# A two-layer encoder with a top-2 mixture of experts on one core: another order of TensorE's work inside an expert block, the last sums in other banks, dense groups begun bank by bank, and group norm's exponentials behind two softmax steps

## The chip, the cores and the metric

The kernel runs on one core of one Trainium2 chip, as one launch. The metric is the device time of the launch in microseconds. Three runs of the kernel before took 1605.06, 1605.08 and 1607.43 us, median 1605.08 us.

## The reference, cut to what matters

512 tokens of width 1024 go through two layers in fp32. Each layer is a mixer with a residual add, then a mixture of experts with a residual add; a last RMSNorm follows.

```
layer 0:  h = rmsnorm(x);  z = h @ w_in (1792 columns: q, k, v of attention, 2 x 512 of a convolution module)
          ya = softmax attention of 8 heads over 2 key heads, head size 64
          yb = silu(groupnorm(depthwise_conv31(a * sigmoid(gate))))        # 8 groups of 64 channels
          x += concat(ya, yb) @ w_out
layer 1:  x += differential_attention(rmsnorm(x)) @ w_out                  # 3072 columns of q, k, v
every layer: h = rmsnorm(x); a group of 4, then the best 2 of its 8 experts per token;
          x[token] += weight * ((silu(h @ w1[e]) * (h @ w3[e])) @ w2[e])   # w1, w3: 1024 x 512, w2: 512 x 1024
```

Each layer has 32 experts of three 2 MiB matrices, so that 192 MiB of expert weights are read per layer.

## The kernel before, in words

**Engines.** Each engine has its own program; semaphores order them. SyncE (SP) issues nearly all loads. TensorE works in order, VectorE (DVE) and ScalarE (ACT) too. PSUM has eight banks, `B[0]` to `B[7]`, of 512 fp32 per partition. fp32 products of the dense projections are made of three fp32r products each: every operand is split into a high part (ACT, `split_hi`, `mixer_input`) and the rest (DVE, `split_lo`, `mixer_input`).

**Dense groups.** `dense` (L372) computes 128 to 512 output columns for all 512 tokens in four banks, in eight steps k over the 1024 inputs: for each bank three matmuls. Groups 0 to 5 belong to layer 0, 6 to 13 to layer 1. The first group of a mixer (`dense(pe, 0, ..., s_lo, 4)` and `dense(pe, NB_L0, ..., s_lo, 4, KD)`) writes the banks in which the transposed rows lie. Before its step k = 0 it waits until four of those banks have been read by ACT and DVE (`first` = 4). In `mixer0` (L942 on ACT, L1208 on DVE) the four parts hi and lo of the input come first, and then, alternately, the split of one weight step and one more part of the input.

**Attention of layer 0.** After the convolution, TensorE forms the group norm's means and variances; ACT takes `Ln` of the four variance tiles (L990), then `Exp` of the four (L993, `s_gnr`), and then runs the softmax loop of 16 steps, two exponentials each (L1003). DVE multiplies by the result of L993 in its own steps n = 2 to 5 (L1290). TensorE may form the scores of step n + 1 when the exponentials of step n - 1 are done.

**Experts.** The router sorts the 1024 (token, expert) pairs into blocks of 32 slots, each block of one expert: 45 blocks in layer 0 and 50 in layer 1. The weights flow through a ring of ten 2 MiB pieces (`refill`, L520 on): a piece of `w1` is loaded anew when the down product (`s_g2`) of the last block of the expert four before is done, `w3` and `w2` when the first product (`s_g1`) of the expert three before is. One block b is this on TensorE (`expert`, L831):

1. the up product, 64 matmuls (L849) into `B[1]`, `s_g1`;
2. `token_sums(0)` (L812): 16 matmuls (L819) that spread the previous block's output `yhi` + `ylo` to tokens 0 to 255, in `B[4]` to `B[7]`; `s_sum`;
3. two transposes of the hidden rows `hh` (L858) into `B[2]`, once ACT's `sgate` (L1116) and DVE's `hh` (L1517) are done; `s_htr`. ACT copies them to `hT` (L1118);
4. `row_transposes()` (L809): two transposes of the gathered rows `xg` of block b + 1 into `B[0]`, `s_xtr`. It waits for the gather of these rows and lets POOL issue the gather for block b + 2 (L1613);
5. the down product, 32 matmuls (L866) into `B[3]`, `s_g2`;
6. `token_sums(1)`: tokens 256 to 511, in `B[4]` to `B[7]` again; so its q = 0 waits for two of DVE's adds of step 2's sums and its q = 2 for all four; `s_sumd`.

DVE, in order: `hh`; four adds of step 2's sums to `X` (L1511, `add_sums(0)`); `xT` from the transposed rows (L1504); `ylo` (L1524), once ACT has made `yhi` (L1123); four adds of step 6's sums. POOL rebuilds the selection matrix `Sm` (L1626) after step 6. After a layer's last block its output is still to be spread: `token_sums(0)`, four adds, `token_sums(1)` (each of its q waits for one of these adds, as both use `B[4]` to `B[7]`), four adds, and then the next RMSNorm.

Of the kernel before, what the change touches and what calls it, by code (L numbers as in the profile page):

```python
# [11 lines left out]
P = 128  # L12
T, D = 512, 1024
# [43 lines left out]
def build(nc, x, consts, params, bucket, norm_final, ev_w_in, ev_w_out, od_w_in, od_w_out, w1, w3, w2, out):  # L57
# [9 lines left out]
    with ctx:  # L67
# [304 lines left out]
        def dense(pe, G, hi, lo, after=None, chunk=None, first=0, base=0):  # L372


            _, whi, wlo = stage(G)
            w = groups[G][2]
            n_banks = w // P if G in FEATURE_MAJOR else TT
            if G >= 2:

                pe.wait_ge(s_gfree[G % 2], 4 * (G // 2 - (G >= NB_L0)))  # L380
            for k in range(KD):
                u = 8 * G + k
                pe.wait_ge(s_ulo, u + 1)
                if chunk:
                    pe.wait_ge(chunk, base + max(k + 1, first))
                for a in range(n_banks):
                    b = bank_of(G, a)[:, :]
                    t = slice(a * P, a * P + P)
                    for n, (wp, xp) in enumerate(((whi, hi), (wlo, hi), (whi, lo))):
                        if G in FEATURE_MAJOR:  # L390
                            lhsT, rhs = wp[:, u % 4, t], xp[:, k, :]
                        else:
                            lhsT, rhs = xp[:, k, t], wp[:, u % 4, 0:w]
                        last = pe.matmul(b, lhsT, rhs, start=(k == 0 and n == 0), stop=(k == KD - 1 and n == 2))  # L394
                    if k == KD - 1:
                        last.then_inc(s_gdone, 4 // n_banks)
                if k < KD - 1:
                    last.then_inc(s_used, 1)
                if after and k in after:
                    after[k]()  # L400
# [154 lines left out]
        def _(pe):  # L555
# [247 lines left out]
            def experts(l):  # L803
# [8 lines left out]
                def token_sums(half, waits):  # L812

                    for t in (2 * half, 2 * half + 1):
                        for part in (yhi, ylo):
                            for q in range(NQ):
                                if t % 2 == 0 and part is yhi and q in waits:
                                    pe.wait_ge(*waits[q])
                                last = pe.matmul(B[4 + q][:, t % 2 * DQ:t % 2 * DQ + DQ], Sm[q * SLOT:q * SLOT + SLOT, t * P:t * P + P],  # L819
                                                 part[q * SLOT:q * SLOT + SLOT, :], start=part is yhi, stop=part is ylo)  # L820
                    last.then_inc((s_sum, s_sumd)[half][l], 1)
# [6 lines left out]
                def expert(e, b0, i=0):  # L828
# [9 lines left out]
                    with pe.Fori(b0, b1) as b:  # L838
# [12 lines left out]
                        last.then_inc(s_g1[l], 1)  # L851
                        pe.wait_ge(s_ylo[l], b + 1)
# [7 lines left out]
                        pe.wait_ge(s_xg[l], 16 * b + 32)  # L860
                        row_transposes().then_inc(s_xtr[l], 1)
# [7 lines left out]
                        token_sums(1, {0: (s_add[l], 8 * b + 3), 2: (s_add[l], 8 * b + 5)})  # L869
# [14 lines left out]
                token_sums(0, {0: (s_add[l], 8 * tot + 1)})  # L884
                token_sums(1, {q: (s_mo[l], q + 1) for q in range(NQ)})
# [8 lines left out]
        def _(act):  # L894
# [47 lines left out]
            def mixer0():  # L942
                rms(0, lambda t: (s_x[t], 16))
                mixer_input(0, 0, hi0, range(4))
                for k in range(4):
                    splits(0, ks=(k,))
                    mixer_input(0, 0, hi0, (k + 4,))
# [43 lines left out]
                for c in range(4):  # L991
                    act.wait_ge(s_grs, c + 1)
                    act.activation(hpad[:, c, 0:T], hpad[:, c, 0:T], ACT.Exp, scale=-0.5).then_inc(s_gnr, 1)  # L993

                N = A_HEADS // 2 * TT
                for n in range(N + 3):
                    if n < N:
                        act.wait_ge(s_nmx[0], n + 1)
                        for o in range(2):
                            if n >= 2:  # L1000
# [3 lines left out]
                                           accum_out=ssum[:, i:i + 1]).then_inc(s_exp[0], 1)  # L1004
                    m = n - 2
# [131 lines left out]
        def _(dve):  # L1137
# [70 lines left out]
            def mixer0():  # L1208
                normalise(0)
                dve.wait_ge(s_par, 16)  # L1210
                mixer_input(0, 0, hi0, lo0, range(4))
                for k in range(4):
                    splits(0, ks=(k,))
                    mixer_input(0, 0, hi0, lo0, (k + 4,))
# [65 lines left out]
                for n in range(N):  # L1280
# [6 lines left out]
                    if 2 <= n < 6:  # L1287
                        c = n - 2
# [96 lines left out]
            def router(l):  # L1385
# [105 lines left out]
                for j in range(2):  # L1491
                    (link if j else count)(dve.tensor_tensor(wgt[:, :, j], lohi[:, :, j], eid[:, :, j], ALU.add))
                dve.tensor_tensor(blkv[:, :, :], blksel[:, :, :], bcast(wgt[:, :, :].rearrange("p t j -> p (t j)"), NBLK + 1), ALU.mult
                                  ).then_inc(s_vsel, 1)
                dve.wait_ge(s_vidx, l + 1)
                dve.tensor_copy(tg[:, :, 1], B[6][:, 0:NBLK + 1]).then_inc(s_gate, 1)

            def experts(l):
                tot = dve.snap(dve.value_load(blkI[0:1, NE:NE + 1], min_val=NE, max_val=NBLK))
# [7 lines left out]
                def add_sums(half, signal):  # L1507

                    for q in range(NQ):
                        xq = X[:, 2 * half:2 * half + 2, q * DQ:q * DQ + DQ]  # L1510
                        dve.tensor_tensor(xq, B[4 + q][:, :].rearrange("p (t c) -> p t c", t=2), xq, ALU.add).then_inc(signal, 1)  # L1511

                dve.wait_ge(s_xtr[l], 2)
                rows()
                with dve.Fori(0, tot) as b:
# [13 lines left out]
                add_sums(0, s_mo[l])  # L1529
# [9 lines left out]
            for l in range(DEPTH):  # L1539
                (mixer0, mixer1)[l]()  # L1540
                router(l)
                experts(l)
# [197 lines left out]
```

## Time and profile before

| | |
|---|---|
| median of 3 runs | 1605.08 us |
| the profiled execution | 1604.94 us |
| its span, first to last instruction | 1603.1 us |
| mean granted TensorE clock | 0.934 of full speed |
| busy: PE / DVE / ACT / POOL | 82% / 57% / 31% / 22% |
| HBM read | 451.68 MB, 286 GB/s over the span |

Busy shares are means over very different stages: the mixer of layer 0 runs until about 280 us, its experts until about 749 us, the mixer of layer 1 until about 1078 us and its experts until about 1591 us. The profile's page gives the shares; the trace behind it tells for each instruction when it began, how long it took, what its engine sat idle for before it, and what released it.

### The profile page before, as it was taken

The page shows a single profiled execution, that of the slowest core. Times are in us where ns is not written, and L with a number is a line of the kernel's source. Part 1 is how long each engine was busy: PE and PEld are TensorE (multiplying, and loading weights), DVE is VectorE, ACT ScalarE, POOL GpSimd, SP SyncE. Part 2 cuts the span into 40 slices and gives each one's busy share as a digit, 9 for nine tenths or more (in the row PEclk, how much of TensorE's full clock was granted, in tenths as well). Part 3 has the DMA queues.
Part 4 walks back from the last instruction along what each step waited for, and adds up shares of the span by engine and source line. Part 5 has one row for each costly group of instructions (what it writes and reads, how often), then busy time and mean ns, then how long its engine had stood idle before and what let it go on. Part 6 is the DMA issues. An engine that isn't in the chain of part 4 may idle for free.

```text
span 1603.1 us, 40553 instructions
## 1 busy us (share of the span) xinstructions
PE 1310.2 (82%) x16382; PEld 851.7 (53%) x16383; DVE 918.9 (57%) x1864; ACT 504.7 (31%) x927; POOL 351.3 (22%) x443
## 2 busy tenths in 40 slices
PE   7998995887886787686999899958858987579884
PEld 5874584554443444355888445845525554335553
DVE  5434735566564656367223797356636765437676
ACT  4516743222221222124222586222212222113222
POOL 4020002333232323132000001023313332213332
PEclk9999997999998989798999999969989999889997
DMA  4313047999999999992323111679999499997972
GB/s 167 106 55 139 2 184 266 393 427 426 429 427 428 428 426 428 429 409 98 102 82 103 50 47 42 274 294 416 428 428 427 170 428 428 426 430 318 426 292 92
DMA packets 60224, 455.66 MB, mean 284 GB/s; under 512 B 6100, under 2 KB 7696, under 8 KB 26816
## 3 DMA queue, kind: packets, MB, share of 16 engines
q1 hardware_dynamic: 53712, 439.01, 66.6%
q0 software_dynamic: 4656, 8.41, 1.4%
q10 hardware_dynamic: 1728, 6.29, 1.0%
q8 instruction: 109, 1.79, 0.4%
q14 instruction: 19, 0.16, 0.0%
HBM read 451.68 MB, written 6.32 MB: 286 GB/s over the span
## 4 chain that ended last, share of the span: by engine, by line
PE 51%; DMA 32%; DVE 7%; issue 5%; ACT 3%; POOL 1%; POOLq 0%; DVEq 0%; SPq 0%; ACTq 0%
DMA wu<-in_w 21%; PE bank L394 18%; PE bank L849 13%; DMA xg<-hn_dram,icol 10%; PE bank L866 5%; PE bank L819 2%; PE bank L628 2%; PE bank L809 2%; PE bank L712 1%; DVE hh L1517 1%; PE bank L724 1%; ACT sgate L1116 1%; PE bank L572 1%; PE bank L858 1%; DVE Pm L1365 1%
## 5 line engine op out<-in xcount | busy, mean ns | idle before, releaser
L849 PE MATMUL bank<-wu,xT 128*32 128x256 f32 x6080 | 387.0, 411 | 137.2 <-DMA wu<-in_w 74.5
L1511 DVE TENSOR_TENSOR X<-bank,X 128x512 f32<-128x512 f32 x776 | 481.0, 682 | 7.8 <-PE bank L819 4.8
L849 PEld LDWEIGHTS bank<-wu,xT 128*32 128x32 f32 x6080 | 207.9, 118 | 289.1 <-issue 191.8
L866 PE MATMUL bank<-wd,hT 128*32 128x256 f32 x3040 | 187.1, 386 | 5.8
L1517 DVE TENSOR_TENSOR hh<-bank,sgate 64x256 f32<-64x256 f32 x95 | 40.4, 426 | 242.3 <-ACT sgate L1116 242.3
L1626 POOL TENSOR_SCALAR Sm<-CT,tgc 128x512 fp32r<-128x512 f32 x95 | 149.5, 1573 | 56.2 <-PE bank L819 56.2
L361 DVE TENSOR_TENSOR wlo<-raw,whi 128x512 fp32r<-128x512 f32 (+1 forms) x112 | 77.9, 706 | 133.5 <-ACT whi L353 133.4
L1116 ACT ACTIVATE sgate<-bank 64x256 f32<-64x256 f32 x95 | 35.8, 377 | 369.2 <-PE bank L849 369.2
L1610 POOL COPY icol<-idxI 128x1 uint32 (+1 forms) x97 | 18.0, 185 | 573.9 <-PE bank L809 546.9
L866 PEld LDWEIGHTS bank<-wd,hT 128*32 128x32 f32 x3040 | 102.8, 110 | 64.2 <-issue 27.0
L1123 ACT ACTIVATE yhi<-bank,tgc 128x256 fp32r<-128x256 f32 x95 | 45.0, 474 | 288.6 <-PE bank L819 288.6
L819 PE MATMUL bank<-yhi,Sm 32*128 32x256 f32 x1552 | 126.5, 331 | 8.8 <-DVE X L1511 8.7
L1524 DVE SCALAR_TENSOR_TENSOR ylo<-bank,tgc,yhi 128x256 fp32r<-128x256 f32 x95 | 46.0, 484 | 139.1 <-ACT yhi L1123 139.1
L819 PEld LDWEIGHTS bank<-yhi,Sm 32*128 32x128 f32 x1552 | 77.2, 184 | 90.6 <-DVE X L1511 54.0
L1613 POOL DMA_INDIRECT xg<-hn_dram,icol x97 | 107.8, 1111 | 74.3 <-POOL icol L1610 74.3
L1116 ACT ACT_TABLE_LOAD x95 | 121.9, 1283 | 1.7
L353 ACT ACTIVATE whi<-raw 128x512 fp32r<-128x512 f32 (+1 forms) x112 | 67.8, 615 | 154.6 <-PE bank L394 148.0
L819 PE MATMUL bank<-ylo,Sm 32*128 32x256 f32 x1552 | 102.9, 278 | 0.0
L394 PE MATMUL bank<-whi,hi 128*128 128x512 f32 x224 | 89.6, 400 | 3.5 <-DVE wlo L361 3.5
L394 PE MATMUL bank<-whi,lo 128*128 128x512 f32 x224 | 87.4, 390 | 0.0
L394 PE MATMUL bank<-wlo,hi 128*128 128x512 f32 x224 | 87.3, 390 | 0.0
L394 PE MATMUL bank<-hi,whi 128*128 128x512 f32 x208 | 81.6, 392 | 2.6 <-DVE lo L1165 2.6
(223 smaller groups left out, 1651.5 us busy)
## 6 DMA issues: line engine op xcount, KB each, us to landing
wu<-in_w SPq DMA_DIRECT2D x124, 2048.0 KB, 31.4
wd<-in_w SPq DMA_DIRECT2D x64, 2048.0 KB, 33.4
raw<-in_od_w_in SPq DMA_DIRECT2D x12, 1024.0 KB, 4.9
wu<-in_w SPq DMA_DIRECT2D x8, 1024.0 KB, 15.8
raw<-in_ev_w_in SPq DMA_DIRECT2D x6, 1024.0 KB, 5.2
raw<-in_ev_w_out SPq DMA_DIRECT2D x4, 1024.0 KB, 7.8
hn_dram<-HN ACTq DMA_DIRECT2D x8, 512.0 KB, 5.9
raw<-in_od_w_out SPq DMA_DIRECT2D x4, 1024.0 KB, 9.5
```

Of the source, the lines that this page charges most:

```text
L353: act.activation(chunked(whi[:, u % 4, 0:w], G, False), chunked(raw[:, c % 2, k % 4, 0:w], G, True), ACT.Copy).then_inc(s_uhi, 1)
L361: dve.tensor_tensor(chunked(wlo[:, u % 4, 0:w], G, False), chunked(raw[:, c % 2, k % 4, 0:w], G, True), chunked(whi[:, u % 4, 0:w].bitcast ...
L394: last = pe.matmul(b, lhsT, rhs, start=(k == 0 and n == 0), stop=(k == KD - 1 and n == 2))
L819: last = pe.matmul(B[4 + q][:, t % 2 * DQ:t % 2 * DQ + DQ], Sm[q * SLOT:q * SLOT + SLOT, t * P:t * P + P], part[q * SLOT:q * SLOT + SLOT, ...
L849: last = pe.matmul(B[1][q * SLOT:q * SLOT + SLOT, 0:HH], xT[:, k, :], WU[slot_of(e, q // 2)][:, k, q % 2 * HH:q % 2 * HH + HH], start=k == ...
L866: last = pe.matmul(B[3][q * SLOT:q * SLOT + SLOT, 0:DQ], hT[:, k, :], WD[slot_of(e, 2)][:, k, q * DQ:q * DQ + DQ], start=k == 0, stop=k == ...
L1116: act.activation(sgate[2 * SLOT:P, :], B[1][0:2 * SLOT, 0:HH], ACT.Silu).then_inc(s_sg[l], 1)
L1511: dve.tensor_tensor(xq, B[4 + q][:, :].rearrange("p (t c) -> p t c", t=2), xq, ALU.add).then_inc(signal, 1)
L1517: dve.tensor_tensor(hh[:, :].rearrange("q (a p) -> q a p", a=2), B[1][2 * SLOT:P, 0:HH].rearrange("q (p a) -> q a p", a=2), sgate[2 * SLOT ...
L1524: dve.scalar_tensor_tensor(out=ylo[:, :], in0=B[3][:, 0:DQ], scalar=tgc[:, 1:2], in1=yhi[:, :].bitcast(F32), op0=ALU.mult, op1=ALU.subtrac ...
L1613: pool.indirect_dma_start(out=xg[:, :], out_offset=None, in_=hn_dram[l].rearrange("t (q c) -> (t q) c", q=NQ), in_offset=bass.IndirectOffs ...
L1626: pool.tensor_scalar(Sm[:, :], iotaT, tgc[:, 0:1], None, ALU.is_equal).then_inc(s_sel1[l], 1)
```

## The change

Five edits.

1. In a block TensorE does the row transposes right after the up product, ahead of the sums. `token_sums` now does one tile t of 128 tokens (8 matmuls): tile 0 after the row transposes, tile 1 after the transposes of `hh`, tiles 2 and 3 after the down product. `s_sum` is signalled with tile 1, `s_sumd` with tile 3. The waits of tile 2 are those that `token_sums(1)` had.
2. After the last block, tiles 0 and 1 go to `B[0]` to `B[3]` (`bank=0`), and no longer wait for the adds of the last block; tiles 2 and 3 stay in `B[4]` to `B[7]`.
3. The first dense group of a mixer waits at k = 0 before each bank for that bank alone; ACT and DVE split the first weight step ahead of the first four parts of the input, and the others follow alternately.
4. ACT does the four `Exp` of the group norm after softmax step n = 1; DVE multiplies in steps 4 to 7.
5. DVE reads the number of blocks in `router`, before it waits for the weights' table, not at the start of `experts`.

```diff
@@ dense
-                if chunk:
+                if chunk and (k or not first):
                     pe.wait_ge(chunk, base + max(k + 1, first))
                 for a in range(n_banks):
+                    if chunk and first and k == 0:
+                        pe.wait_ge(chunk, base + a + 1)
@@ token_sums
+                def token_sums(t, waits=(), bank=4):
+                    for part in (yhi, ylo):
+                        for q in range(NQ):
+                            if part is yhi and q in waits:
+                                pe.wait_ge(*waits[q])
+                            last = pe.matmul(B[bank + q][:, t % 2 * DQ:t % 2 * DQ + DQ], Sm[q * SLOT:q * SLOT + SLOT, t * P:t * P + P],
+                                             part[q * SLOT:q * SLOT + SLOT, :], start=part is yhi, stop=part is ylo)
+                    if t % 2:
+                        last.then_inc((s_sum, s_sumd)[t // 2][l], 1)
@@ expert, TensorE
                         last.then_inc(s_g1[l], 1)
+                        pe.wait_ge(s_xg[l], 16 * b + 32)
+                        row_transposes().then_inc(s_xtr[l], 1)
                         pe.wait_ge(s_ylo[l], b + 1)
                         pe.wait_ge(s_sel1[l], b + 1)
                         token_sums(0, {0: (s_add[l], 8 * b + 1)})
...
                         last.then_inc(s_htr[l], 1)
-                        pe.wait_ge(s_xg[l], 16 * b + 32)
-                        row_transposes().then_inc(s_xtr[l], 1)
+                        token_sums(1)
                         wait_piece(2)
...
                         last.then_inc(s_g2[l], 1)
-                        token_sums(1, {0: (s_add[l], 8 * b + 3), 2: (s_add[l], 8 * b + 5)})
+                        token_sums(2, {0: (s_add[l], 8 * b + 3), 2: (s_add[l], 8 * b + 5)})
+                        token_sums(3)
@@ after the last block, TensorE (DVE: add_sums(0, s_mo[l], bank=0))
-                token_sums(0, {0: (s_add[l], 8 * tot + 1)})
-                token_sums(1, {q: (s_mo[l], q + 1) for q in range(NQ)})
+                pe.wait_ge(s_xT[l], tot + 1)
+                token_sums(0, bank=0)
+                token_sums(1, bank=0)
+                token_sums(2, {0: (s_add[l], 8 * tot + 1)})
+                token_sums(3)
@@ mixer0, ACT (DVE alike)
+                splits(0, ks=(0,))
                 mixer_input(0, 0, hi0, range(4))
-                for k in range(4):
+                for k in range(1, 4):
                     splits(0, ks=(k,))
-                    mixer_input(0, 0, hi0, (k + 4,))
+                    mixer_input(0, 0, hi0, (k + 3,))
+                mixer_input(0, 0, hi0, (7,))
@@ mixer0, ACT: the four Exp of L993 stand in the softmax loop
+                    if n == 1:
+                        for c in range(4):
+                            act.wait_ge(s_grs, c + 1)
+                            act.activation(hpad[:, c, 0:T], hpad[:, c, 0:T], ACT.Exp, scale=-0.5).then_inc(s_gnr, 1)
@@ mixer0, DVE
-                    if 2 <= n < 6:
-                        c = n - 2
+                    if 4 <= n < 8:
+                        c = n - 4
```

## Rows read from the trace of the kernel before

**Rows 1.** The page's chain of work that ended last, share of the span by line

```profile
DMA wu<-in_w 21%; PE bank L394 18%; PE bank L849 13%; DMA xg<-hn_dram,icol 10%; PE bank L866 5%; PE bank L819 2%; PE bank L628 2%; PE bank L809 2%; PE bank L712 1%; DVE hh L1517 1%; PE bank L724 1%; ACT sgate L1116 1%; PE bank L572 1%; PE bank L858 1%; DVE Pm L1365 1%
```

**Rows 2.** One block in the timeline: start us, us, engine, line, operation, count, [idle before]

```profile
301.18 3.66 PE L849 MATMUL bank<-wu,xT 128*32 128x256 f32 x64 [0.76 <-issue]
...
305.31 0.43 DVE L1517 TENSOR_TENSOR hh<-bank,sgate 64x256 f32<-64x256 f32 x1 [1.41 <-ACT sgate L1116]
305.77 2.48 DVE L1511 TENSOR_TENSOR X<-bank,X 128x512 f32<-128x512 f32 x4
...
306.12 0.44 PE L809 MATMUL bank<-CT,xg 128*128 128x128 f32 x2
...
306.64 1.93 PE L866 MATMUL bank<-wd,hT 128*32 128x256 f32 x32
...
308.51 0.39 PE L819 MATMUL bank<-yhi,Sm 32*128 32x256 f32 x4
...
308.97 0.28 PE L819 MATMUL bank<-ylo,Sm 32*128 32x256 f32 x4
...
309.90 3.66 PE L849 MATMUL bank<-wu,xT 128*32 128x256 f32 x64 [0.65 <-issue]
```

**Rows 3.** L849 in three stretches: us, PE and PEld busy (x matmuls), clock, DMA, GB/s

```profile
676.40:735.20 58.80, 28.23 (x448) 15.54 (x448) 0.95 0.78 329
1200.80:1274.00 73.20, 34.44 (x576) 19.03 (x576) 0.98 0.71 298
1433.30:1576.00 142.70, 63.59 (x1088) 35.53 (x1088) 0.99 0.79 327
```

**Rows 4.** TensorE idle before the row transposes (L809), same stretches in turn: us, times

```profile
  DMA xg<-hn_dram,icol: 0.7, 2
```
```profile
  DMA xg<-hn_dram,icol: 2.1, 3
```
```profile
  DMA xg<-hn_dram,icol: 3.1, 6
```

**Rows 5.** GB/s that the DMA engines moved, 1240 to 1280 us, slices of 1 us

```profile
GB/s 434 414 418 426 434 434 442 451 430 397 254 197 82 0 33 98 0 0 0 0 0 0 94 0 0 0 0 0 0 0 13 0 0 0 0 279 279 393 377 459
```

**Rows 6.** The chain in order of time: start us, us, what (last wait for weights)

```profile
1393.88 39.41 DMA wu<-in_w
```

**Rows 7.** Timeline after the last block, layer 0, then layer 1

```profile
738.89 1.57 POOL L1626 TENSOR_SCALAR Sm<-CT,tgc 128x512 fp32r<-128x512 f32 x1 [6.59 <-PE bank L819]
...
739.68 2.47 DVE L1511 TENSOR_TENSOR X<-bank,X 128x512 f32<-128x512 f32 x4
...
746.80 2.48 DVE L1511 TENSOR_TENSOR X<-bank,X 128x512 f32<-128x512 f32 x4 [1.31 <-PE bank L819]
```
```profile
1580.48 2.47 DVE L1511 TENSOR_TENSOR X<-bank,X 128x512 f32<-128x512 f32 x4
...
1588.09 2.48 DVE L1511 TENSOR_TENSOR X<-bank,X 128x512 f32<-128x512 f32 x4 [1.31 <-PE bank L819]
```

**Rows 8.** Timeline, start of layer 0's first dense group

```profile
3.59 1.03 SPq L331 DMA_DIRECT2D raw<-in_ev_w_in  x2
...
14.57 2.73 DVE L1165 SCALAR_TENSOR_TENSOR lo<-bank,PR,hi 128x512 fp32r<-128x512 f32 x4 [1.76 <-ACT hi L909]
...
17.95 0.50 PE L394 MATMUL bank<-whi,hi 128*128 128x512 f32 x1 [3.53 <-DVE wlo L361]
```

**Rows 9.** DMA issues of 3.5 to 3.7 us: KB each, median us to landing

```profile
raw<-in_ev_w_in SPq DMA_DIRECT2D x1, 1024.0 KB, 10.0
```

**Rows 10.** Timeline, ACT before and in the softmax loop of layer 0

```profile
143.09 2.19 ACT L993 ACTIVATE hpad<-hpad 128x512 f32<-128x512 f32 x4
...
150.25 0.69 ACT L1003 ACTIVATE P<-bank,nmx 128x512 f32<-128x512 f32 x1 [2.30 <-DVE nmx L1284]
```

**Rows 11.** The chain at the start of layer 1's first dense group

```profile
757.20 2.74 DVE lo L1165 x4
```

**Rows 12.** Timeline, the first block of layer 0

```profile
280.60 0.42 DVE L1504 TENSOR_TENSOR xT<-bank,PR 128x256 f32<-128x256 f32 x1 [0.69 <-PE bank L809]
```

More of the change, by code:

```diff
@@ L810, in row_transposes @@
                     return last
[L812 to L821, printed above, removed]
+                def token_sums(t, waits=(), bank=4):
[7 more added lines that the diff above has]
+                        last.then_inc((s_sum, s_sumd)[t // 2][l], 1)
                 def block_start(e, i=0):
@@ L990, in mixer0 @@
                     act.activation(hpad[:, c, 0:T], B[c][:, :], ACT.Ln, bias=cst("eps5")).then_inc(s_grs, 1)
-                for c in range(4):
-                    act.wait_ge(s_grs, c + 1)
-                    act.activation(hpad[:, c, 0:T], hpad[:, c, 0:T], ACT.Exp, scale=-0.5).then_inc(s_gnr, 1)
                 N = A_HEADS // 2 * TT
@@ L1210, in mixer0 @@
                 dve.wait_ge(s_par, 16)
+                splits(0, ks=(0,))
                 mixer_input(0, 0, hi0, lo0, range(4))
-                for k in range(4):
+                for k in range(1, 4):
                     splits(0, ks=(k,))
-                    mixer_input(0, 0, hi0, lo0, (k + 4,))
+                    mixer_input(0, 0, hi0, lo0, (k + 3,))
+                mixer_input(0, 0, hi0, lo0, (7,))
                 splits(0, ks=range(4, KD))
@@ L1494, in router, with experts @@
                                   ).then_inc(s_vsel, 1)
+                tot = dve.snap(dve.value_load(blkI[0:1, NE:NE + 1], min_val=NE, max_val=NBLK))
                 dve.wait_ge(s_vidx, l + 1)
                 dve.tensor_copy(tg[:, :, 1], B[6][:, 0:NBLK + 1]).then_inc(s_gate, 1)
-            def experts(l):
-                tot = dve.snap(dve.value_load(blkI[0:1, NE:NE + 1], min_val=NE, max_val=NBLK))
+                return tot
+            def experts(l, tot):
                 gain = par("nffn")[:, l * KD:l * KD + KD].rearrange("p (q a) -> p a q", a=2).unsqueeze(3).broadcast_to([P, 2, NQ, SLOT])
@@ L1505, in rows, with add_sums @@
                                       B[0][:, 0:2 * P].rearrange("p (a q s) -> p a q s", a=2, s=SLOT), gain, ALU.mult).then_inc(s_xT[l], 1)
-                def add_sums(half, signal):
+                def add_sums(half, signal, bank=4):
                     for q in range(NQ):
                         xq = X[:, 2 * half:2 * half + 2, q * DQ:q * DQ + DQ]
-                        dve.tensor_tensor(xq, B[4 + q][:, :].rearrange("p (t c) -> p t c", t=2), xq, ALU.add).then_inc(signal, 1)
+                        dve.tensor_tensor(xq, B[bank + q][:, :].rearrange("p (t c) -> p t c", t=2), xq, ALU.add).then_inc(signal, 1)
                 dve.wait_ge(s_xtr[l], 2)
@@ L1528, in experts @@
                 dve.wait_ge(s_sum[l], tot + 1)
-                add_sums(0, s_mo[l])
+                add_sums(0, s_mo[l], bank=0)
                 dve.wait_ge(s_sumd[l], tot + 1)
@@ L1540, in _ @@
                 (mixer0, mixer1)[l]()
-                router(l)
-                experts(l)
+                tot = router(l)
+                experts(l, tot)
                 combine(l)
```

## The prediction

> **What bounds the kernel now.** I read the chain of work that ended last first: 21% of it are loads of expert weights, 18% dense matmuls, 13% up products, 10% gathers of rows [rows 1]. So the expert stages are partly bound by the weights' transfer and partly by TensorE's block and its gather, and the next question is where. I then took the chain in order of time. Its last wait for weights is the piece of 39.41 us from 1393.88 [rows 6], which ends at 1433.3. From there to the last block TensorE never waits for weights: 1088 up matmuls, 17 blocks of 64 [rows 3]. In layer 0 the same is so from 676.4, for 7 blocks. A third such stretch lies inside layer 1: from 1200.8 to 1274.0 there are 9 blocks, and at its end the DMA engines stand still for some 17 us because the ring is full [rows 3, 5]; they start again when the ninth block's up product frees pieces. All weights that follow land later by whatever that moment slips. In the rest of the expert stages blocks wait for weights, and some 0.5 us more or less per block disappears in those waits.
>
> Last I read one block [rows 2]. From an up product to the next it takes 8.72 us (301.18 to 309.90). Its path is: up product; DVE's `hh`, done at 305.74; transposes of `hh`; the copy `hT`; down product from 306.64; sums from 308.51; then 0.65 us of loop end. The first half's sums and the row transposes lie beside it, in the shadow of `hh` and `hT`.
>
> **Edit 1, the block.** What moves inside the two shadows costs nothing there. Behind the up product there is 0.9 us until `hh` is done; row transposes (0.44) and 8 sums (about 0.5) fit. Between the transposes of `hh` (306.12) and the down product (306.64) there were 0.52 us of row transposes; now there are 8 sums of about 0.51 (16 take 308.51 to 309.25, 0.74; the first pair of groups 0.22 + 0.29).
>
> But the first half's sums are now complete only after tile 1, near 306.63, and not before `hh`. DVE's four adds, 2.48 us, so far began right behind `hh` at 305.77 and ended at 308.25, 0.26 before the second sums' start at 308.51. Now they begin at 306.68 and end at 309.16. Tile 2's third matmul waits for all four of them, so it begins at 309.21 in place of 308.51: 0.70 later. Two of the 16 matmuls are already out, so I take **0.68 us per block** for what follows: sums, loop end, next up product. Behind the waiting matmul are queued 13 sums and the next block; who waits for them is ACT's `yhi` and POOL's `Sm`, each with over 2 us of slack until the next sums. `xT` comes behind the adds at 309.1 to 309.6, before the next up product. Lower bound 0.5 (sums of tile 1 as fast as 0.3, taken out of the same rows), upper bound 0.95 (the wait also delays the loop end's own instructions, and tile 1 pushes the down product by 0.1). DVE is busy for about 6.3 of the 9.4 us, so it does not become the bound itself.
>
> How many blocks count? 7 + 8 + 17 = 32 (of the stretch of 9, the last one frees the ring before its own stall): 32 x 0.68 = +21.8.
>
> In these stretches the gather was late in 11 blocks, for 0.7 + 2.1 + 3.1 = 5.9 us [rows 4]. The gather for b + 2 starts at the row transposes of b and must be back at those of b + 1: it has one block period, wherever in the block they stand. A longer period therefore covers that lateness. I take 5.0 of the 5.9 as covered (the longest wait was over 1 us and leaves a rest): **-5.0**. Sum of edit 1: **+16.8**. Moving the transposes earlier gains nothing by itself. POOL's queue gets the gather before the selection as before, SP's queue is untouched, apart from pieces that are freed later by the stall where the ring is full; that is counted.
>
> **Edit 2, the end of a layer.** Before: last block's adds 739.68 to 742.15, sums, adds, sums, adds until 749.28 [rows 7]. After, on the same scale: `Sm` is ready at 740.46, tiles 0 and 1 go to the banks 0 to 3 before 742.15, so DVE's next four adds follow at once, to 744.63; tiles 2 and 3 are summed under them, and the last four end at 747.11. Gain 2.2. In layer 1 by the same steps 1582.95 + 2 x 2.48 = 1587.91 for 1590.57: 2.7. **-4.9** together; the RMSNorm behind it hangs on the last adds both times. Bounds: 0 to -6.
>
> **Edit 3, the first dense group.** Layer 1: the four `lo` take 2.74 us from 757.20 [rows 11], and TensorE begins behind the fourth. It can now begin behind the first and follows one bank per 0.68: 3 x 0.68 = **-2.1**. Layer 0: the first weight half is issued at 3.59 and takes 10.0 us [rows 8, 9], it lands at 13.6, while the first `hi` was made just before. ACT's split (0.65) now stands ahead of it, so the `lo` shift by 0.4, the fourth ends at 17.7, step 1 starts at 18.4. Before, step 0 began at 17.95 and takes 12 x 0.23 = 2.75, so step 1 at 20.7: **-2.3**. Bounds for both: 0 to -5; if the weights came 2 us later the layer 0 part would be gone.
>
> **Edit 4.** The four `Exp` take 2.19 us from 143.09, ahead of the first softmax step [rows 10]. TensorE's third scores wait for that step, and ACT's third step sits idle for 2.30 us before 150.25. Moved behind step 1, the `Exp` fill that idle time: **-2.2**. DVE's four products move by two steps, same number. Bounds -1 to -2.5.
>
> **Edit 5.** DVE was idle for 0.69 before the first `xT` though the transposes had ended about 0.35 earlier [rows 12]; the read is now covered by TensorE's 2 us of table product. **-0.3** per layer, -0.6; bounds 0 to -1.
>
> **Sum.** +16.8 - 4.9 - 2.1 - 2.3 - 2.2 - 0.6 = +4.7. The profiled execution took 1604.94 us (span 1603.1 and 1.84 around it), 0.14 under the median of the runs. 1604.94 + 4.7 = 1609.6, on the median's scale **1609.8 us**. The gains at the edges are sure in sign; the loss per block is small and is paid 32 times.
>
> **Rivals.**
>
> *The stall is swallowed by the loop end.* Between the last sum and the next expert's up product there are 0.65 us in which TensorE is waiting for nothing that the profile shows [rows 2]. If the engine's sequencer can work through its loop-end instructions while tile 2's third matmul waits, these 0.65 lie beside the stall. That happens only where the next block belongs to another expert. The third stretch tells how often: 138.1 us hold 16 periods (142.7 less the last up product and `hh`), less 3.1 for late gathers and 1.4 for its first up product at a lower clock, 133.6; 16 x 8.07 (8.72 without a gap) are 129.1; the other 4.5 are 7 gaps of 0.65. So about 12 of the 32 stalls would be gone, 8.2 us, and 2 us of lateness that they cover come back: 4.7 - 6.2 = -1.5, so 1603.6. Nothing in the rows excludes it; against it stands that the gap of 0.65 is there at all, though TensorE had 16 short sums queued in front of it.
> The Trainium skill, "Perfetto Trace Analysis", section "Tensor Engine Instruction (MATMUL, LD_WEIGHTS)", has it so: an instruction is pushed into a wait queue and the sequencer is then free to decode the next one before the semaphore is satisfied. By that rule this rival holds; whether it holds across a loop's end no row here shows.
>
> *The stall does not bite.* If the first half's adds are done in time after all (tile 1 out earlier, the down product or the transposes a little later anyway), only the edges remain: -12.1 in all, 1593.0. It decides at a stall of 0.53 us: 32 x 0.53 - 5.0 = 12.0, the edges' gain. Under about 0.43 the kernel is faster by over 0.2%. For it speaks that TensorE had 0.26 us of slack there; against it that the adds are one unbroken piece of 2.48 behind a signal that is 0.9 later.
>
> *More than the stall.* With the row transposes at the head of the block, a late gather now holds back the sums, the transposes of `hh` and, through tile 1, the adds. If 10 of the 32 blocks still have a gather late by 0.5 us, +5: 1615.
>
> **How the numbers follow.** Forecast 0.50; swallowed 0.18; does not bite 0.17; more 0.15. What a measurement can tell here is 0.2%, 3.2 us: slower begins at 1608.3, faster ends at 1601.9. Forecast: a per-block cost of 0.6 to 0.8 gives 1607 to 1614, so 0.41 slower and 0.09 same. Swallowed: 0.14 same, 0.04 faster. Does not bite: faster. More: slower. That is slower 0.56, same 0.23, faster 0.21. The range reaches from 1597.0, inside the rival that does not bite, to 1616.0, with 0.2 left outside; the forecast's own range is 1606 to 1614.
>
> **What would show it.** In the changed trace: the adds at L1511 that follow `hh` start 0.9 us after it and not at once; TensorE is idle before the third sum of tile 2, released by an add, in nearly every block; a block without other waits takes 9.4 us where it took 8.72, and 8.75 where it took 8.07; idle time before the row transposes shrinks to under 2 us in the three stretches; the last adds of a layer form one piece of about 7.4 us with no gap; the first dense matmul of layer 1 starts within 0.8 us of the first `lo`; the third softmax step of layer 0 starts 2.2 us earlier. Wrong I am if blocks keep 8.7 and 8.0 us, or if the stretches without weight waits begin elsewhere.

## The result, and the profile after

The changed kernel took 1615.94 us, median of 7 runs (1611.48 to 1619.90), the kernel before in the same comparison 1606.01 us, median of 7 (1604.18 to 1610.33). The ratio is 1.0063, 95% interval 1.0046 to 1.0079: the change makes the kernel slower by 9.9 us. The forecast had the sign, and less than half the size (+4.7). The profiled execution took 1615.53 us, its span is 1613.6 us, the mean granted clock 0.942 (0.934 before).

First the page's chain that ended last, by line; it answers to [rows 1].

```profile
PE bank L396 18%; PE bank L851 17%; DMA wu<-in_w 11%; DVE X L1523 9%; DMA xg<-hn_dram,icol 6%; PE bank L820 5%; PE bank L630 2%; DVE hh L1530 1%; ACT sgate L1125 1%; PE bank L862 1%; PE bank L714 1%; PE bank L726 1%; PE bank L690 1%; PE bank L679 1%; PE bank L574 1%
```

DVE's adds (`X`, now L1523) were not among the 15 lines of [rows 1] and are now 9% of the chain. The waits for weights fell from 21% to 11% (a second trace of each kernel has 17% and 12%); part of the time that TensorE spent waiting is now spent in longer blocks. Next, one block in the timeline, against [rows 2]. Tile t is the group of tokens 128 t to 128 t + 127; L811 are the row transposes, L820 the sums, L862 the transposes of `hh`, L851 the up product.

```profile
415.09 0.42 DVE L1530 TENSOR_TENSOR hh<-bank,sgate 64x256 f32<-64x256 f32 x1 [10.32 <-ACT sgate L1125]
...
415.66 0.30 PE L862 MATMUL bank<-CT,hh 64*128 64x64 f32 x2 [0.25 <-DVE hh L1530]
...
416.12 0.28 PE L820 MATMUL bank<-ylo,Sm 32*128 32x256 f32 x4
...
416.45 2.48 DVE L1523 TENSOR_TENSOR X<-bank,X 128x512 f32<-128x512 f32 x4 [0.94 <-PE bank L820]
...
418.29 0.38 PE L820 MATMUL bank<-yhi,Sm 32*128 32x256 f32 x2
...
418.99 0.38 PE L820 MATMUL bank<-yhi,Sm 32*128 32x256 f32 x2 [0.33 <-DVE X L1523]
419.00 0.49 PE L820 MATMUL bank<-ylo,Sm 32*128 32x256 f32 x4
419.22 0.39 PE L820 MATMUL bank<-yhi,Sm 32*128 32x256 f32 x4
419.34 0.39 PE L820 MATMUL bank<-ylo,Sm 32*128 32x256 f32 x4
...
419.78 3.66 PE L851 MATMUL bank<-wu,xT 128*32 128x256 f32 x64
```

`hh` is done at 415.51. The adds start 0.94 after it, where they followed at once. Two matmuls of tile 2 go out at 418.29, the third waits for the fourth add until 418.99. From `hh` to the next up product it takes 4.27 us; before, with the same expert in both blocks, it was 3.47. With a new expert it was 4.16 to 4.20 ([rows 2]: 305.74 to 309.90) and is now 4.93. Blocks without another wait take 8.80 us where they took 8.03, and 9.50 for 8.73.

L851 in the three stretches without waits for weights, now with their own ends; [rows 3] had 58.80, 73.20 and 142.70 us for the same matmuls.

```profile
671.00:734.00 63.00, 28.83 (x448) 15.84 (x448) 0.95 0.72 305
1197.90:1275.30 77.40, 34.44 (x576) 18.99 (x576) 0.98 0.66 275
1434.50:1588.70 154.20, 65.01 (x1088) 36.08 (x1088) 0.98 0.73 303
```

TensorE's idle time before the row transposes (L811) in the first and the third of them, against 0.7 and 3.1 in [rows 4]; in the second, 2.1 before, there is none left.

```profile
  DMA xg<-hn_dram,icol: 0.2, 1
```
```profile
  DMA xg<-hn_dram,icol: 0.8, 2
```

The edges, from the timeline: the first dense matmul of layer 0 [rows 8], the third softmax step [rows 10], the adds that end each layer [rows 7].

```profile
15.48 0.47 PE L396 MATMUL bank<-whi,hi 128*128 128x512 f32 x1 [0.89 <-DVE lo L1174]
...
143.25 2.19 ACT L1013 ACTIVATE hpad<-hpad 128x512 f32<-128x512 f32 x4
145.33 0.69 ACT L1008 ACTIVATE P<-bank,nmx 128x512 f32<-128x512 f32 x1
...
739.54 7.26 DVE L1523 TENSOR_TENSOR X<-bank,X 128x512 f32<-128x512 f32 x12
...
1593.85 7.25 DVE L1523 TENSOR_TENSOR X<-bank,X 128x512 f32<-128x512 f32 x12
```

TensorE is idle for 0.9 us ahead of the dense work of layer 0 (3.5 before) and starts 0.2 behind the first `lo`, the exponentials fill the idle time ahead of the third softmax step, and each layer ends with twelve adds in one piece.

Where the time went, taken from the starts of the up products of blocks 0 to 94 (layer 1 begins with block 45), in us. Each column is the mean of two traces of one kernel (the second traces were taken later, below):

| stretch | before | after | difference | forecast |
|---|---|---|---|---|
| start to block 0 | 281.5 | 276.1 | -5.4 | -4.8 |
| 0 to 38 (waits for weights) | 394.9 | 394.9 | 0 | 0 |
| 38 to 44 | 52.9 | 58.0 | +5.1 | +3.5 |
| 44 to 45 (end of layer 0, mixer 1) | 347.1 | 342.4 | -4.7 | -3.9 |
| 45 to 56 (waits for weights) | 122.4 | 125.1 | +2.7 | 0 |
| 56 to 64 | 69.4 | 73.8 | +4.4 | +3.6 |
| 64 to 78 (waits for weights) | 163.0 | 163.0 | 0 | 0 |
| 78 to 94 | 138.5 | 149.3 | +10.8 | +8.3 |
| 94 to the end | 31.7 | 29.5 | -2.2 | -2.0 |
| sum | 1601.2 | 1611.9 | +10.7 | +4.7 |

### The profile page after: what moved, and what is told of

The parts are those of the page before. It is cut to its first block, busy times and chain, and to the rows that moved or that the text cites. A ratio compares the mean times of both kernels' runs of the same rounds, so it can differ in the third digit from the quotient of the medians.

```text
span 1613.6 us, 40553 instructions
## 1 busy us (share of the span) xinstructions
PE 1350.4 (84%) x16382; PEld 874.8 (54%) x16383; DVE 916.6 (57%) x1864; ACT 504.5 (31%) x927; POOL 351.2 (22%) x443
## 4 chain that ended last, share of the span: by engine, by line
PE 54%; DMA 18%; DVE 15%; issue 8%; ACT 3%; POOL 0%; DVEq 0%; SPq 0%; POOLq 0%; ACTq 0%
PE bank L396 18%; PE bank L851 17%; DMA wu<-in_w 11%; DVE X L1523 9%; DMA xg<-hn_dram,icol 6%; PE bank L820 5%; PE bank L630 2%; DVE hh L1530 1%; ACT sgate L1125 1%; PE bank L862 1%; PE bank L714 1%; PE bank L726 1%; PE bank L690 1%; PE bank L679 1%; PE bank L574 1%
## 5 line engine op out<-in xcount | busy, mean ns | idle before, releaser
L1523 DVE TENSOR_TENSOR X<-bank,X 128x512 f32<-128x512 f32 x776 | 480.7, 683 | 96.5 <-PE bank L820 96.5
L851 PE MATMUL bank<-wu,xT 128*32 128x256 f32 x6080 | 379.5, 405 | 111.8 <-issue 68.9
L851 PEld LDWEIGHTS bank<-wu,xT 128*32 128x32 f32 x6080 | 205.5, 116 | 259.4 <-issue 160.8
L820 PE MATMUL bank<-yhi,Sm 32*128 32x256 f32 x1552 | 172.2, 355 | 35.3 <-DVE X L1523 31.5
L820 PEld LDWEIGHTS bank<-yhi,Sm 32*128 32x128 f32 x1552 | 95.1, 183 | 116.4 <-issue 53.7
L869 PEld LDWEIGHTS bank<-wd,hT 128*32 128x32 f32 x3040 | 108.2, 110 | 53.1 <-issue 20.2
L820 PE MATMUL bank<-ylo,Sm 32*128 32x256 f32 x1552 | 126.3, 290 | 0.0
L396 PE MATMUL bank<-whi,hi 128*128 128x512 f32 x224 | 89.6, 400 | 0.9 <-DVE lo L1174 0.9
L820 PEld LDWEIGHTS bank<-ylo,Sm 32*128 32x128 f32 x1552 | 89.0, 185 | 0.0
```

What stands on the lines that cost most here:

```text
L820: last = pe.matmul(B[bank + q][:, t % 2 * DQ:t % 2 * DQ + DQ], Sm[q * SLOT:q * SLOT + SLOT, t * P:t * P + P], part[q * SLOT:q * SLOT + SLO ...
L851: last = pe.matmul(B[1][q * SLOT:q * SLOT + SLOT, 0:HH], xT[:, k, :], WU[slot_of(e, q // 2)][:, k, q % 2 * HH:q % 2 * HH + HH], start=k == ...
L869: last = pe.matmul(B[3][q * SLOT:q * SLOT + SLOT, 0:DQ], hT[:, k, :], WD[slot_of(e, 2)][:, k, q * DQ:q * DQ + DQ], start=k == 0, stop=k == ...
L1523: dve.tensor_tensor(xq, B[bank + q][:, :].rearrange("p (t c) -> p t c", t=2), xq, ALU.add).then_inc(signal, 1)
```

## The experiments

All times are medians; the ratio is to the kernel before in the same comparison, with its 95% interval. The theory: tile 1, and with it `s_sum`, signals 0.9 late, the adds end late, and every block that waits for no weights pays it. The rival: the row transposes at the head of the block cost the time, since a late gather now holds up everything.

### The old order in the block, other edits kept

```
                         last.then_inc(s_g1[l], 1)
-                        pe.wait_ge(s_xg[l], 16 * b + 32)
-                        row_transposes().then_inc(s_xtr[l], 1)
...
                         token_sums(0, {0: (s_add[l], 8 * b + 1)})
+                        token_sums(1)
...
                         last.then_inc(s_htr[l], 1)
-                        token_sums(1)
+                        pe.wait_ge(s_xg[l], 16 * b + 32)
+                        row_transposes().then_inc(s_xtr[l], 1)
```

> The changed kernel with TensorE's order inside a block put back (both tiles 0 and 1 ahead of the transposes of hh, row transposes behind them); edits 2 to 5 stay. Theory (the late tile 1 costs 0.76 us in every block that waits for no weights): blocks are back at 8.0 and 8.7 us, the edges keep their gains (about 5.5 at the start, 5.1 between the layers with L0's end, 2.9 at the end), so 12 to 14 us under the kernel before, 1592 to 1594. Rival (the other edits cost something too, through the transfers of weights that start at other moments): the gains at the edges are eaten in waits for weights, 1600 to 1606.

1592.19 us; ratio 0.9921 (0.9905 to 0.9936). Blocks are back at 8.03 and 8.75 us. DVE's adds, all 776, in the groups by line, here and then in the changed kernel (busy us, mean ns, idle us before them):

```profile
L1523 DVE TENSOR_TENSOR X<-bank,X 128x512 f32<-128x512 f32 x776 | 480.7, 683 | 3.0
```
```profile
L1523 DVE TENSOR_TENSOR X<-bank,X 128x512 f32<-128x512 f32 x776 | 480.7, 683 | 96.5 <-PE bank L820 96.5
```

The adds no longer wait. Edits 2 to 5 together are worth 13.5 us by the medians (10.3 to 15.3 by the interval); forecast 12.1. This version beats both kernels.

### Edit 1 alone on the kernel before

The diff is that of edit 1 ahead of the prediction; the last sums stay in `B[4]` to `B[7]`, tile by tile, with the old waits.

> The kernel before with edit 1 alone (the order inside a block). Theory (edit 1 is the whole loss and the edits add up): what the changed kernel has over the one with the old block order, +22 to +24 us on the kernel before, 1628 to 1630. Rival (the weights' transfer gives slack back when the edges are not shortened): +17, as was forecast for edit 1, 1623.

1627.42 us; ratio 1.0141 (1.0122 to 1.0159), +21.8 us. The forecast had +16.8 for edit 1, which lies outside the interval (19.6 to 25.5). With the experiment above the parts nearly add up: 21.8 - 13.5 = 8.3, where 9.9 was measured for the whole.

### Row transposes early, tile 1 on time

```
                         token_sums(0, {0: (s_add[l], 8 * b + 1)})
+                        token_sums(1)
...
                         last.then_inc(s_htr[l], 1)
-                        token_sums(1)
```

> The changed kernel with tile 1 back beside tile 0, but the row transposes still right behind the up product. Theory (the lateness of tile 1 is the loss): the adds start at once behind hh, the stall before tile 2's third matmul is gone; row transposes and 16 sums take 0.44 + 0.74 where hh is done after 0.94, so the transposes of hh come 0.25 late, 32 x 0.25 = 8 less what it covers of late gathers: 1597 to 1601. Rival (the early row transposes are the loss, because a late gather now holds up the whole block): within 3 us of the changed kernel, 1613 to 1616.

1596.87 us; ratio 0.9945 (0.9929 to 0.9961). The rival is out: with the row transposes still early and tile 1 on time, 19 of the 23.7 us that lie between the changed kernel and the one with the old order are gone. My own 0.25 per block was wrong as well; undisturbed blocks keep 8.03. In one of them, at 1501.17, the adds begin 0.20 behind `hh`, which is less than the 0.26 of slack that TensorE had behind them. What is left shows in a block with a late gather, in the timeline:

```profile
1508.59 0.42 DVE L1530 TENSOR_TENSOR hh<-bank,sgate 64x256 f32<-64x256 f32 x1 [0.61 <-ACT sgate L1125]
1509.30 0.44 PE L811 MATMUL bank<-CT,xg 128*128 128x128 f32 x2 [1.18 <-DMA xg<-hn_dram,icol]
...
1510.46 1.89 DVE L1523 TENSOR_TENSOR X<-bank,X 128x512 f32<-128x512 f32 x3 [1.45 <-PE bank L820]
1510.71 0.28 ACT L1127 ACTIVATE hT<-bank 128x128 f32<-128x128 f32 x1 [2.15 <-PE bank L863]
```

`hh` was ready at 1509.01, and its transposes stood behind the row transposes and the sums; that block took 9.99 us. In their old place they follow the transposes of `hh`, so that the wait begins later and `hT` is made beside it; that this is the whole of the remaining 4.7 us was not tried by itself. Over the 27 periods that are counted two experiments below this trace has 233.2 us for 229.2 to 230.3, so 3 to 4 us lie in the blocks.

### Tile 1 late, row transposes in their old place

```
                         last.then_inc(s_g1[l], 1)
-                        pe.wait_ge(s_xg[l], 16 * b + 32)
-                        row_transposes().then_inc(s_xtr[l], 1)
...
                         token_sums(1)
+                        pe.wait_ge(s_xg[l], 16 * b + 32)
+                        row_transposes().then_inc(s_xtr[l], 1)
```

> The changed kernel with the row transposes back before the down product, tile 1 still behind the transposes of hh. Theory: the adds still start 0.9 late and the stall stays 0.76 per block, but the first block of layer 1 is no longer held up by its gather and the second layer's transfers start about 3 us earlier: 1612 to 1614. Behind the transposes of hh there are 0.4 + 0.44 of work where 0.52 were free, which the stall behind it covers. Rival (the early row transposes are the loss): 1594 to 1597, near the kernel with the old block order.

1612.07 us; ratio 1.0044 (1.0029 to 1.0060). The lateness of tile 1 alone costs 19.9 us against the old order. Adds idle 89.6 us in this trace, all for tile 1's sums.

### Tile 1 still later: behind the row transposes

The lines are against the kernel of the experiment above.

```
                         last.then_inc(s_htr[l], 1)
-                        token_sums(1)
                         pe.wait_ge(s_xg[l], 16 * b + 32)
                         row_transposes().then_inc(s_xtr[l], 1)
+                        token_sums(1)
```

> The kernel with only tile 1 late (row transposes before the down product, 1612.1 us), with tile 1 now behind the row transposes too: hh, its transposes, row transposes, tile 1, down product. Theory (a block pays what the signal of tile 1 is late, one for one): the adds begin 0.37 later than there, near 1.3 behind hh, the block takes 0.37 more, 9.2 and 9.9 us, and little lateness of gathers is left to cover: 32 x 0.37 = 12 more, 1622 to 1625. Rival (what the blocks pay is a fixed cost of splitting the sums in two, such as the switch of row groups, and not the time of the signal): no change, 1611 to 1614.

1627.38 us; ratio 1.0126 (1.0111 to 1.0142): 15.3 over the experiment above, and more than the 1622 to 1625 that I expected. The rival, a fixed cost of splitting the sums, is out. The timeline of a block:

```profile
1492.30 0.43 DVE L1530 TENSOR_TENSOR hh<-bank,sgate 64x256 f32<-64x256 f32 x1 [0.68 <-ACT sgate L1125]
...
1494.04 2.48 DVE L1523 TENSOR_TENSOR X<-bank,X 128x512 f32<-128x512 f32 x4 [1.31 <-PE bank L820]
...
1496.57 0.38 PE L820 MATMUL bank<-yhi,Sm 32*128 32x256 f32 x2 [0.41 <-DVE X L1523]
```

The adds start 1.31 behind `hh` in place of 0.94, 0.37 later, and blocks take 9.13 to 9.22 and 9.87 where they took 8.76 to 8.84 and 9.50: 0.35 to 0.37 more, one for one. The 27 periods from the second block of each stretch on (39 to 44, 57 to 64, 79 to 94) took 229.2 to 230.3 us in the four kernels with the old order and edited edges, 246.5 with tile 1 late and 258.2 here. That is 0.62 and then 0.43 more per period; the first step is smaller than the 0.76 of an undisturbed block because it also covered late gathers, the second had none left to cover (L811 has no idle time for a gather in the last stretch of either trace). In this trace one up product (block 93) also ran at a lower clock, 5.35 us for 3.66; without it the second step is 0.37. Another, at block 38, took 6.02 where it took 3.66 in the trace of the experiment above.

### The last 16 sums by pairs of banks

```
-                        token_sums(2, {0: (s_add[l], 8 * b + 3), 2: (s_add[l], 8 * b + 5)})
-                        token_sums(3)
+                        for pair in ((0, 1), (2, 3)):
+                            pe.wait_ge(s_add[l], 8 * b + (3, 5)[pair[0] // 2])
+                            for t in (2, 3):
+                                for part in (yhi, ylo):
+                                    for q in pair: ...
```

> The changed kernel with the last 16 sums of a block in another order: the 8 into B[4] and B[5] (both tiles), which need only the first two adds, ahead of the 8 into B[6] and B[7], which need all four. Theory (the 0.76 us is the wait for the fourth add plus the 13 or 14 sums queued behind it): only 8 sums are left behind the wait, 8 x 0.053 = 0.43 in place of 0.73, so 0.3 us per block for 32 blocks, 1606 to 1609. Rival (two row groups at a time run less side by side than four, so that 8 sums take as long as 14 did): no gain, 1614 to 1617. Third (the stall is not what the blocks pay for, but the later order of the next block's start): no gain either, though the wait behind which TensorE stands is visibly shorter.

1612.98 us; ratio 1.0048 (1.0033 to 1.0063), not told from the changed kernel by its interval. The timeline, two matmuls in each row:

```profile
1447.76 2.48 DVE L1529 TENSOR_TENSOR X<-bank,X 128x512 f32<-128x512 f32 x4 [0.94 <-PE bank L820]
...
1450.30 0.39 PE L877 MATMUL bank<-yhi,Sm 32*128 32x256 f32 x2
1450.52 0.28 PE L877 MATMUL bank<-ylo,Sm 32*128 32x256 f32 x2
1450.64 0.27 PE L877 MATMUL bank<-yhi,Sm 32*128 32x256 f32 x2
1450.76 0.27 PE L877 MATMUL bank<-ylo,Sm 32*128 32x256 f32 x2
1451.00 1.29 PE L851 MATMUL bank<-wu,xT 128*32 128x256 f32 x20
```

A round of two sums takes the 0.12 us of a round of four (in the changed kernel's block above the rounds of four begin at 419.22 and 419.34), so the eight sums behind the wait take nearly what fourteen did: 8.74 for 8.80 us per block. The rival holds. It also tells why my credit of "two of the 16 matmuls are already out" was none: they are half a round, and the other half takes as long.

### The edges one by one, on the version with the old block order (1592.19)

Edit 2 undone: `token_sums(0)` to `(3)` in `B[4]` to `B[7]` with the old waits, `add_sums(0, s_mo[l])`.

> The changed kernel with the old order in the block, and edit 2 undone (the last sums in the banks 4 to 7 again). Theory: the ends of the two layers take 2.2 and 2.7 us more, 4.9 over the kernel with only the block order put back, which took 1592.2: 1597. Rival (the end of layer 0 is hidden behind the raw weights of the next dense groups or the start of layer 1's transfers): only the second, 2.7, counts: 1595.

1594.89 us; ratio 0.9933 (0.9911 to 0.9956), +2.7, though the intervals of the two versions overlap. From block 94 on its trace needs 2.3 us more, from block 44 to 45 it needs 1.2 more. So 3.6 by the traces, where the forecast had 4.9; the layer 0 half is smaller than thought. There the adds do end 2.35 earlier with the edit, but 1.1 of it is gone again before the first dense matmul, which starts 8.7 us behind the last add in place of 7.6.

Edit 3 undone:

```
-                if chunk and (k or not first):
+                if chunk:
                     pe.wait_ge(chunk, base + max(k + 1, first))
...
-                    if chunk and first and k == 0:
-                        pe.wait_ge(chunk, base + a + 1)
```

and the splits in their old order.

> The changed kernel with the old order in the block, and edit 3 undone (dense groups begun after four banks, splits in the old order). Theory: 2.3 to 2.9 us more at the start of layer 0 and 3.5 more at the start of layer 1, where the forecast had 2.1: 1598 in all for the 1592.2 without this. Rival (the gain in layer 1 was the higher clock that the changed kernel happened to have there, not the edit): 2.3 + 2.1 = 4.4, 1596.6.

1599.99 us; ratio 0.9969 (0.9954 to 0.9983), +7.8 for a forecast of 4.4. The lines of the first dense group show where it comes from in these two traces; windows of its first 48 matmuls (us; PE and PEld busy; granted clock; DMA share; GB/s), in this kernel and then in the version with edit 3:

```profile
17.54:30.20 12.66, 12.66 (x48) 10.25 (x49) 0.87 0.15 43
```
```profile
15.82:26.84 11.02, 11.02 (x48) 9.09 (x49) 1.00 0.26 80
```

It starts 1.7 earlier with the edit, and besides needs 1.6 less, at full clock. The same in layer 1: 96 matmuls in 23.0 us at 0.94 without, in 21.6 at 1.00 with it. Not every trace without the edit loses the clock (last section), so how much of the 3.4 us beyond the forecast is the clock's stays open.

Edit 4 undone (the four `Exp` ahead of the softmax loop, DVE's products in steps 2 to 5):

> The changed kernel with the old order in the block, and edit 4 undone (the four exponentials of the group norm ahead of the first softmax step). Theory: third softmax step 2.1 to 2.4 us later behind the Ln, and all of it reaches the first up product: 2.2 over the kernel with only the block order put back (1592.2), 1594.4. Rival (the loss is made good by idle time in later softmax steps, or the trace of before only showed chance): within 1 us of it.

1594.37 us; ratio 0.9924 (0.9910 to 0.9937), +2.2, as forecast, though the intervals of the two versions overlap. From ACT's table load ahead of the first `Ln` to the first up product it takes 142.0 us, with the edit 140.0.

### Both kernels once more, for a second trace each

> The kernel before once more, for a second trace of it: which of the differences between two traces are the edits', and which come with any run. Theory: the up products that follow a wait for weights take 3.7 to 6.5 us as it happens, and the path from the first block of layer 1 to its block 56 varies by 1 to 3 us between runs of one kernel (122.2 us before, 125.2 in the changed kernel); blocks without a wait keep 8.03 and 8.74 us within 0.02. Rival: this path takes 122 us again, and the 2.9 us there were the edit's.

> The changed kernel once more, for a second trace of it. Theory (the seven spans that differ by the clock of the product behind a wait are chance, the blocks are not): blocks without a wait take 8.80 and 9.50 us again; the product that follows a wait for weights, and the first dense matmuls, take one of two levels as it happens, up to 2.6 us each; the first block of layer 1 to its block 56 takes 124 to 126 us, since the order in the block and not chance makes it longer than the 122.2 and 122.5 of the two traces before. Rival: 122 to 123, chance alone.

1601.30 and 1612.18 us, one run each. Undisturbed blocks took 8.03 and 8.75, and 8.80 and 9.50, again. From block 45 to 56: 122.5 and 125.0 us (122.2 and 125.2 in the first traces), so the 2.7 of the table came again, against my expectation for the first of the two; what they consist of is taken up below. What does vary is the up product behind a wait for weights: at block 38, 6.3 and then 3.7 us in the kernel before.

## Where the prediction was right, and which step failed

**Right.** The sign; the mechanism; the 0.94 and the one piece of adds; that 0 to 38 and 64 to 78 lose nothing; that the longer block covers the gathers' lateness (5.9 us of idle time became 1.0, I had taken 5.0 as covered; over the 27 periods 20.5 - 16.4 = 4.1). The edges: -12.1 forecast, -13.5 measured, near it partly by luck (below).

**The step that failed is edit 1's size**: forecast +16.8, measured +21.8 alone on the kernel before. The path was right; what a block pays was put too low, and so was what is paid outside the 32 blocks (at nothing). Three terms of it:

- "I take 0.68 us per block": it is 0.76 (8.03 to 8.80, 8.73 to 9.50). The third matmul of tile 2 comes 3.48 behind `hh` where the sums began 2.77 behind it, 0.71, and from there to the next up product it takes 0.79 and not 0.70, since a half round lasts as long as a whole one. Over 30 periods that is 2.4 us.
- "In the rest of the expert stages blocks wait for weights, and some 0.5 us more or less per block disappears in those waits." Not from 45 to 56: +2.7. I had counted none of these blocks. The first part of it is block 55, because block 56 does not wait for weights. Here is the start of block 56, in the kernel before and in the changed one.

```profile
1200.92 1.51 PE L849 MATMUL bank<-wu,xT 128*32 128x256 f32 x12 [7.71 <-issue]
```
```profile
1197.93 1.51 PE L851 MATMUL bank<-wu,xT 128*32 128x256 f32 x12 [7.50 <-issue]
```

  TensorE is idle for 7.4 to 7.8 us there in all 13 traces, released by nothing that the profile shows, and for 7.4 to 9.3 ahead of blocks 13, 28 and 74; by the code these are new rounds of the loop over ten experts. So block 55 pays its stall in full: from the end of its up product to block 56 it takes 12.0 to 12.1 us in the seven traces with tile 1 on time, 12.5 to 12.9 in the five with edit 1 or with tile 1 alone late, and 13.1 with tile 1 still later. That is 0.6 of the 2.7.

  The other 2.1 are no stall. The ring is full when layer 1 begins, and the transfers go on when block 45's up product ends, 4.9 and 5.1 us after its start in the kernel before, 6.4 and 6.0 in the changed one. The weights of block 55 land 99.6 to 99.8 us behind that end in 12 of the 13 traces (100.3 in the other), whatever the order in the block. The up product of block 55 itself took 5.4 and 5.5, then 6.1 and 5.7. But in the four versions with the old order and edited edges the two up products also took 5.8 to 6.4 and 5.9 to 6.2, and these need 123.6 to 124.7 us from 45 to 56, 1.7 more than the kernel before. So this part does not come from edit 1. In block 45 TensorE got its higher clock 2.6 and 3.0 us after the block's start in the two traces of the kernel before, and after 4.4 to 5.9 us in the other eleven. What ties that to an edit, or whether the two were chance, stays open.

  What follows in block 45, on the other hand, costs nothing later, though it looks as if it did. Windows from 6 us after its start in the changed kernel, from 6 us in the second trace of the kernel before, and in the version with the old order (busy shares; the last three columns are clock, DMA share, GB/s):

```profile
1078.78:1080.78 2.00, 0.65 (x10) 0.20 (x2) 0.43 (x1) 0.38 (x1) 0.00 (x0) 1.00 0.63 125
1080.78:1082.78 2.00, 2.00 (x28) 1.21 (x30) 0.47 (x1) 0.28 (x1) 0.85 (x2) 0.76 0.72 295
```
```profile
1079.96:1081.96 2.00, 0.66 (x4) 0.40 (x4) 1.97 (x5) 0.28 (x1) 0.00 (x0) 1.00 1.02 288
```
```profile
1072.49:1074.49 2.00, 1.62 (x28) 0.94 (x20) 1.07 (x3) 0.56 (x2) 0.00 (x0) 1.00 0.70 141
1074.49:1076.49 2.00, 1.94 (x34) 1.13 (x32) 2.00 (x5) 0.09 (x1) 0.87 (x2) 1.00 0.70 270
```

  Block 45 took 14.2 and 15.1 us in the changed kernel, 11.3 in the kernel before and 11.1 to 11.6 with the old order. Yet with the old order the DMA engines run at nearly the same low share behind the up product, and with only tile 1 late block 45 took 12.4 us and the stretch was the longest of all, 125.7.
- The up product behind the wait at block 78 took 6.4 and 6.0 us for 5.0 and 5.2: +1.1. In other kernels it took from 3.7 to 6.5. The traces can't tell this from chance. In edit 1's own trace it took 6.5.

**Edge terms that were off and partly cancelled.** Edit 3 gave 7.8 for 4.4; every trace with it kept the clock in the dense groups, behind a shorter idle time. Edit 2 gave 2.7 to 3.6 for 4.9. Edit 4 gave the 2.2 forecast. Edit 5 was not tried by itself: the idle time before the first `xT` fell from 0.69 to 0.36, as its 0.3 has it.

**The rivals.** *Swallowed by the loop end* is refuted: with a new expert the up product comes 4.93 behind `hh` for 4.20, the same 0.7 to 0.8 as without one. The rule in the Trainium skill, "Perfetto Trace Analysis", section "Tensor Engine Instruction (MATMUL, LD_WEIGHTS)", that the sequencer is free while an instruction waits, does not shorten the end of this loop: its 0.7 us came behind the stall and not beside it. Why, no run shows. *Does not bite* is refuted by the 0.33 of idle time in the block, and by the last experiment on tile 1. *More than the stall* had the right time (1615) by a wrong cause: gathers were late in 3 of the blocks, for 1.0 us in all. Put back behind the wait, the row transposes save 3.9 by the medians (1612.07), with intervals that overlap.

## What to carry to other kernels

Work moved out of one shadow is only free if nobody waits for its signal: follow the signal, not the instruction, to the engine that waits for it and from there to who waits for that engine; here 0.9 us of lateness met 0.26 us of slack, and was paid in every block that was not waiting for memory anyway. Count the blocks that pay from where the last wait for weights ends, and look inside the other stages too for a block that is followed by something else than such a wait, as block 55 is here. Keep edits apart: 13.5 us of gain were hidden under 22 us of loss, and the best version is the change without its first edit.

## What the runs showed of the hardware

- Sums with 32 rows of stationary data, 256 columns each, go out in rounds: a round takes 0.12 us whether it has four matmuls on four row groups or two on two.
- TensorE's clock at the start of a dense stage. Without edit 3 it had been idle 3.5 us ahead of the first group of layer 0, and in two of four traces part of the first 48 matmuls ran at the lower level (12.6 us at 0.86 and 0.87 of 2.4 GHz, else 11.0 at 1.00); in layer 1, behind 2.6 to 2.9 us, too two of the four. With edit 3 the idle time is 0.9 to 1.7 in layer 0 and 0.7 to 0.9 in layer 1, and all nine traces took 11.0 us in layer 0 and 21.6 to 21.7 in layer 1.
- An up product behind a wait for weights took 3.66 to 6.6 us for the same 64 matmuls, and not alike in two traces of one kernel; behind the idle time of 7.4 to 9.3 us ahead of blocks 13, 28, 56 and 74 it took 5.1 to 8.3. The granted clock was 0.50 to 0.79 in those that took over 4.9. With such a place in front of each of the stretches that set the end, this alone moves a run by some microseconds.
